# Reordering the head of an eight-core hybrid encoder block: unread products, weights by chunk, bias and halo products later, and the last 1/rms on ScalarE

## What was changed

- TensorE issues 26 products of the identity whose result (bank 7) nobody reads, in four places between the first transposes; the bias product moves behind the first transposes, and ScalarE's copy of it behind two squares.
- w_in is laid out so that each GLU chunk (its a and g columns) is a load of its own with its own semaphore; the loads of chunks 2 and 3 and of u are issued behind the halo's 1/rms. The halo's products move from ahead of chunk 2 to ahead of chunk 3.
- VectorE builds the conv weights (`cw`) right behind the first GLU chunk, not behind the gates of group 0. It scales the tiles of the next group later, and ScalarE squares them later. SyncE's loads of x 4 to 7 wait for the second chunk's weights.
- For the last tile, ScalarE takes a square root and VectorE a reciprocal and both scalings; before, GpSimd made 1/rms by a power, and ScalarE and VectorE scaled a half each.

```diff
-        win = win_f.rearrange("p (q c n) -> p q c n", q=4, c=8)
+        win_b = win_f[:, 0:8192].rearrange("p (k c n) -> p k c n", k=4, c=8)
+        win_v = win_f[:, 8192:12288].rearrange("p (c n) -> p c n", c=8)
+        win_u = win_f[:, 12288:16384].rearrange("p (c n) -> p c n", c=8)
...
-            sp.wait_ge(s["d_wb0"], 16)
+            sp.wait_ge(s["d_wb1"], 16)
             sp.wait_ge(s["a_sq1"], 4)
             for k in range(4):
                 load_x(4 + k)
...
             x_rsqrt(1)
-            load_win(1, 0, 4096, "d_wb0")
+            load_win(0, 2048, "d_wb0")
             x_rsqrt(2)
-            load_win(2, 0, 4096, "d_wb1")
+            load_win(2048, 4096, "d_wb1")
             x_rsqrt(3)
-            load_win(3, 0, 4096, "d_wu")
             x_rsqrt(4)
+            load_win(4096, 6144, "d_wb2")
+            load_win(6144, 8192, "d_wb3")
+            load_win(12288, 16384, "d_wu")
...
-            pe.wait_ge(s["d_bs"], 16)
-            pe.matmul(bank(6), lhsT=ones[0:1, :], rhs=bsrow[0:1, :], start=True, stop=True).then_inc(s["p_bs"], 1)
-            held[6] = (s["a_bs"], 1)
+            def keep_warm(n):
+
+                for _ in range(n):
+                    pe.matmul(bank(7), lhsT=identb, rhs=identb.unsqueeze(1).broadcast_to([128, 4, 128]), start=True, stop=True)
...
+            keep_warm(5)
             transposes(0, 0)
+
+            pe.wait_ge(s["d_bs"], 16)
+            pe.matmul(bank(6), lhsT=ones[0:1, :], rhs=bsrow[0:1, :], start=True, stop=True).then_inc(s["p_bs"], 1)
+            held[6] = (s["a_bs"], 1)
+            keep_warm(9)
             transposes(1, 1)
+            keep_warm(8)
+            transposes(2, 0)
+            keep_warm(4)
             z_v_half(0, 0)
-            transposes(2, 0)
             z_v_half(1, 0)
...
                     for k in range(4):
-                        if k == 2:
+                        if k == 3:
                             z_halo()
-                        if k == 3:
 
                             pe.wait_ge(s["v_ones"], 1)
                             pe.wait_ge(s["v_wst"], 2)
...
             x_square(0)
-            act.wait_ge(s["p_bs"], 1)
-            act.copy(out=bsb, in_=bank(6).rearrange("p (h i) -> p h i", h=4)).then_inc(s["a_bs"], 1)
             x_square(1)
             evacuate(0, 0)
             x_square(2)
             evacuate(1, 1)
+            act.wait_ge(s["p_bs"], 1)
+            act.copy(out=bsb, in_=bank(6).rearrange("p (h i) -> p h i", h=4)).then_inc(s["a_bs"], 1)
             x_square(3)
...
                         tanh(glu_of(0, k), ZB_BANKS[k][0])
-                        if k >= 2:
-                            x_square(2 * k)
-                            x_square(2 * k + 1)
+                    x_square(4)
+                    x_square(5)
...
                     gelu_u(i, h)
+                    if i == 0 and h == 0:
+                        x_square(6)
+                        x_square(7)
...
             for j in range(4):
+                if j == 2:
+                    act.wait_ge(s["a_sq3"], 1)
+                    act.activation(out=std, in_=ss3[:, 0:1], func=AF.Sqrt, scale=1.0).then_inc(s["a_std"], 1)
                 y_square(NT - 4 + j)
-            act.wait_ge(s["v_og"], 1)
-            act.wait_ge(s["g_r3"], NT)
-            act.activation(out=ot[3][:, 512:1024], in_=ot[3][:, 512:1024], func=AF.Identity,
-                           scale=r3[:, NT - 1:NT]).then_inc(s["a_oh"], 1)
-            act.wait_ge(s["a_oh"], 1)
+            act.wait_ge(s["a_lh"], 1)
+            act.wait_ge(s["v_eps"], 1)
+            act.wait_ge(s["a_std"], 1)
+            act.activation(out=std, in_=ss3h, func=AF.Sqrt, scale=1.0, bias=ss3e).then_inc(s["a_std"], 1)
+            act.wait_ge(s["v_out"], NT + 1)
             act.dma_start(out=y_v[:, NT - 1, 512:1024], in_=ot[3][:, 512:1024]).then_inc(s["d_yh"], 16)
...
+                dve.wait_ge(s["a_sq3"], NT)
+                dve.tensor_scalar(out=ss3e, in0=ss3[:, t:t + 1], scalar1=RMS_EPS, scalar2=1.0, op0=ALU.add,
+                                  op1=ALU.mult).then_inc(s["v_eps"], 1)
+                output(NT - 2)
+                dve.wait_ge(s["a_std"], 2)
+                dve.reciprocal(out=r3[:, t:t + 1], in_=std).then_inc(s["v_r3"], 1)
...
+                for lo in (0, 512):
+                    dve.scalar_tensor_tensor(out=ot[3][:, lo:lo + 512], in0=xres[:, t, lo:lo + 512], scalar=r3[:, t:t + 1],
+                                             in1=g3row[:, lo:lo + 512], op0=ALU.mult, op1=ALU.mult).then_inc(s["v_out"], 1)
...
                 v_normal(4 * i + 1)
-                if i == 0:
-                    glu(glu_of(0, 0), ZB_BANKS[0][1])
                 v_stats(4 * i + 3)
                 v_normal(4 * i + 2)
                 v_normal(4 * i + 3)
                 if i == 0:
+                    glu(glu_of(0, 0), ZB_BANKS[0][1])
+
+                    id_b = cpk[:, C_ID32:C_ID32 + 32].unsqueeze(1).broadcast_to([128, 16 * QUADS, 32])
+                    cw_b = cpk[:, C_CWQ:C_CWQ + 16 * QUADS].unsqueeze(2).broadcast_to([128, 16 * QUADS, 32])
+                    dve.scalar_tensor_tensor(out=cw[:], in0=cw_b, scalar=0.5, in1=id_b, op0=ALU.mult, op1=ALU.mult).then_inc(
+                        s["v_cw"], 1)
                     glu(glu_of(0, 1), ZB_BANKS[1][1])
                     dve.wait_ge(s["d_wst"], 16)
...
+                    glu(glu_of(0, 2), ZB_BANKS[2][1])
                     dve.wait_ge(s["a_thh"], 1)
                     dve.wait_ge(s["p_zh"], 1)
                     dve.scalar_tensor_tensor(out=hsth, in0=sigh, scalar=1.0, in1=bank(7, 128), op0=ALU.add,
                                              op1=ALU.mult).then_inc(s["v_gluh"], 1)
-                    glu(glu_of(0, 2), ZB_BANKS[2][1])
...
+                    glu(glu_of(0, 3), ZB_BANKS[3][1])
                     xs_tile(4)
-                    glu(glu_of(0, 3), ZB_BANKS[3][1])
-                    xs_tile(5)
...
                     gate_u(i, h)
-                    if i == 0 and h < 2:
-                        xs_tile(6 + h)
+                    if i == 0 and h == 0:
+                        xs_tile(5)
+                    elif i == 0 and h == 1:
+                        xs_tile(6)
+                        xs_tile(7)
```

More of the change, by code:

```diff
@@ L40 @@
 SEMS = (
-    "d_cpk", "d_g1", "d_xh", "d_x0", "d_x1", "d_x2", "d_x3", "d_wb0", "d_wb1", "d_wv0", "d_wv1", "d_wu", "d_wst", "d_bs", "d_wout",
+    "d_cpk", "d_g1", "d_xh", "d_x0", "d_x1", "d_x2", "d_x3", "d_wb0", "d_wb1", "d_wb2", "d_wb3", "d_wv0", "d_wv1", "d_wu", "d_wst", "d_bs", "d_wout",
     "d_g2", "d_g3", "d_wa_0", "d_wa_1", "d_wb_0", "d_wb_1", "d_wm", "d_wd_0", "d_wd_1", "d_hsth", "d_hst0", "d_hst1", "d_hst2", "d_hst3", "d_hs0", "d_hs1",
     "d_T0", "d_T1", "d_y0", "d_y1", "d_y2", "d_y3", "d_yh",
-    "a_warm", "a_bs", "a_sq1", "a_T", "a_gv", "a_gu", "a_th", "a_thh", "a_cT", "a_cn", "a_si", "a_sq2", "a_sl", "a_sq3", "a_lh", "a_oh",
+    "a_warm", "a_bs", "a_sq1", "a_T", "a_gv", "a_gu", "a_th", "a_thh", "a_cT", "a_cn", "a_si", "a_sq2", "a_sl", "a_sq3", "a_lh", "a_std",
     "v_small", "v_grow", "v_cw", "v_wst", "v_ones", "v_bias", "v_xs", "v_glu", "v_gluh", "v_vst", "v_vn", "v_tmp", "v_ya", "v_cst",
-    "v_res", "v_act", "v_acc", "v_lh", "v_og", "v_out",
+    "v_res", "v_act", "v_acc", "v_lh", "v_eps", "v_r3", "v_out",
     "p_T", "p_g", "p_bs", "p_rs", "p_zh", "p_zb", "p_zv", "p_sp", "p_zu", "p_cv", "p_E1", "p_E2", "p_F", "p_gu", "p_dn", "p_lh",
@@ L182, in build_program @@
         ss3h = stats[:, 221:222]
+        ss3e = stats[:, 222:223]
+        std = stats[:, 223:224]
         HALO_N = 4
@@ L360, in y_rsqrt @@
                 rsqrt(r3[:, t:t + 1], ss3[:, t:t + 1], RMS_EPS, "g_r3")
[L362 to L371, removed]
             def load_gate_up(p):
@@ L391, in load_down, with load_win @@
                 gp.dma_start(out=wdb[b][:, 0:1024 * n], in_=wd_d[:, f0:f0 + 1024 * n]).then_inc(s[f"d_wd_{b}"], 16)
-            def load_win(q, lo, hi, done):
-                lo, hi = 4096 * q + lo, 4096 * q + hi
+            def load_win(lo, hi, done):
                 gp.dma_start(out=win_f[:, lo:hi], in_=win_d[:, lo:hi]).then_inc(s[done], 16)
@@ L399, in pool_program @@
             gp.wait_ge(s["d_x0"], 16)
-            load_win(0, 0, 2048, "d_wv0")
+            load_win(8192, 10240, "d_wv0")
             x_rsqrt(0)
-            load_win(0, 2048, 4096, "d_wv1")
+            load_win(10240, 12288, "d_wv1")
             x_rsqrt(1)
-            load_win(1, 0, 4096, "d_wb0")
+            load_win(0, 2048, "d_wb0")
             x_rsqrt(2)
-            load_win(2, 0, 4096, "d_wb1")
+            load_win(2048, 4096, "d_wb1")
             x_rsqrt(3)
-            load_win(3, 0, 4096, "d_wu")
             x_rsqrt(4)
+            load_win(4096, 6144, "d_wb2")
+            load_win(6144, 8192, "d_wb3")
+            load_win(12288, 16384, "d_wu")
             for i in range(NG):
@@ L441, in pool_program @@
                 y_rsqrt(t)
-            y_rsqrt_last()
```

(39 more changed lines are left out.)

## The program it belongs to

```python
xn = rms_norm(h, norm1_g)
z = jnp.einsum('bsd,de->bse', xn, w_in)            # 1024 -> 2048: u, v, a, g of 512 each
z_a, z_b = z[..., :1024], z[..., 1024:]
y_a = gmlp_spatial_gating(z_a, ...)                # gelu; u * (W_s LN(v) + b_s), blocks of 128
y_b = conformer_conv_module(z_b, ...)              # a * sigmoid(g), causal depthwise conv of 31, LN, silu
h = h + jnp.einsum('bse,ed->bsd', jnp.concatenate([y_a, y_b], -1), w_out)
h = h + swiglu(rms_norm(h, norm2_g), w_gate, w_up, w_down)   # hidden 2816
return rms_norm(h, final_norm_g)
```

## Where the time went without the edit

| | |
|---|---|
| time, median of 3 runs (lowest to highest) | 710.26 us (710.01 to 713.25) |
| the profiled execution: time | 711.45 us |
| its span, slowest core (all cores) | 709.9 us (702.9 to 709.9) |
| TensorE busy | 681.6 us, 96% |
| VectorE, ScalarE, GpSimd busy | 308.5, 183.3, 96.2 us |

### Its profile

One profiled execution on the slowest core, in us unless ns is written; L12 is line 12 of the kernel. 1 busy time (PEld: TensorE's weight loads), 2 busy tenths in 40 slices (PEclk: granted clock), 3 DMA queues, 4 the chain that ended last, 5 costly groups with the idle time before them and its releaser, 6 DMA issues.

```text
span 709.9 us, 11019 instructions; the slowest of 8 cores (702.9 to 709.9 us)
## 1 busy us (share of the span) xinstructions
PE 681.6 (96%) x3632; PEld 317.5 (45%) x3696; DVE 308.5 (43%) x371; ACT 183.3 (26%) x301; POOL 96.2 (14%) x216
## 2 busy tenths in 40 slices
PE   4998999999999999999999999999999999999995
PEld 1543544543544544444444444444444444444442
DVE  2477266265464254523323233233333333356535
ACT  4442553553353341111111111111111111123213
POOL 2322233233202310100100000100010000011102
PEclk9999999999999999999999999999999999999998
DMA  8988994397179754391640000730016300022212
GB/s 193 180 209 148 139 230 78 81 164 120 47 126 151 102 82 84 85 160 37 92 87 0 1 1 0 119 60 1 0 18 103 60 0 1 1 90 90 118 60 118
DMA packets 52184, 61.00 MB, mean 86 GB/s; under 512 B 32002, under 2 KB 42370, under 8 KB 51108
## 3 DMA queue, kind: packets, MB, share of 16 engines
q1 hardware_dynamic: 46340, 36.45, 22.7%
q0 software_dynamic: 5648, 23.60, 21.1%
q10 hardware_dynamic: 144, 0.26, 0.1%
HBM read 66.03 MB, written 10.52 MB: 108 GB/s over the span
## 4 chain that ended last, share of the span: by engine, by line
PE 77%; DMA 14%; issue 2%; SPq 2%; DVE 2%; ACT 1%; POOL 1%; POOLq 0%; DVEq 0%; ACTq 0%
PE psall L591 43%; PE psall L604 19%; DMA h_scratch<-arena 4%; PE psall L573 4%; PE psall L529 4%; DMA arena<-arena 4%; PE psall L471 2%; PE psall L619 2%; DMA arena<-w_in 2%; DMA arena<-x 2%; DMA arena<-h_scratch 2%; SPq L253 1%; PE psall L544 1%; PE psall L516 1%; DMA arena<-bsb 1%
## 5 line engine op out<-in xcount | busy, mean ns | idle before, releaser
L591 PE MATMUL psall<-arena 128*128 128x512 bf16 x1379 | 314.3, 379 | 2.6 <-DMA arena<-w_up 0.7
L591 PEld LDWEIGHTS psall<-arena 128*128 128x128 bf16 x1408 | 137.5, 98 | 167.2 <-issue 2.0
L604 PE MATMUL psall<-arena 128*128 128x512 bf16 x627 | 148.5, 379 | 0.7
L983 DVE TENSOR_TENSOR arena<-arena,psall 128x512 bf16<-128x512 f32 x88 | 60.5, 688 | 191.5 <-PE psall L591 183.6
L812 ACT ACTIVATE arena<-psall 128x512 f32<-128x512 f32 x88 | 52.2, 595 | 315.9 <-PE psall L591 315.9
L989 DVE TENSOR_TENSOR arena<-arena,psall 128x1024 f32<-128x1024 f32 x72 | 88.0, 1222 | 84.1 <-PE psall L604 84.1
L604 PEld LDWEIGHTS psall<-arena 128*128 128x128 bf16 x640 | 62.5, 98 | 75.8 <-issue 0.5
L729 ACT ACTIVATE arena<-arena 128x1024 bf16<-128x1024 f32 (+2 forms) x50 | 52.0, 1040 | 104.1 <-DVE arena L975 43.6
L332 POOL TENSOR_SCALAR arena<-arena 128x1 f32<-128x1 f32 (+1 forms) x80 | 23.8, 298 | 274.4 <-ACT arena L729 206.5
L471 PE MATMUL psall<-arena 128*128 128x512 bf16 x248 | 56.1, 379 | 0.4
L573 PE MATMUL psall<-arena 128*128 128x512 bf16 x251 | 55.6, 379 | 0.3
(11 more groups left out here) (72 smaller groups left out, 316.5 us busy)
## 6 DMA issues: line engine op xcount, KB each, us to landing
arena<-h_scratch SPq DMA_DIRECT2D x32, 270.0 KB, 8.3
arena<-x SPq DMA_DIRECT2D x16, 512.0 KB, 10.2
y<-arena SPq DMA_DIRECT2D x15, 512.0 KB, 2.6
arena<-w_gate POOLq DMA_DIRECT2D x9, 512.0 KB, 8.5
arena<-w_up POOLq DMA_DIRECT2D x9, 512.0 KB, 12.6
arena<-w_in POOLq DMA_DIRECT2D x3, 1024.0 KB, 18.5
arena<-w_down POOLq DMA_DIRECT2D x3, 1024.0 KB, 8.8
arena<-w_down POOLq DMA_DIRECT2D x2, 1280.0 KB, 19.6
```

The costliest lines, as they stand in the source:

```text
L591: ins = pe.matmul(bank(bk), lhsT=wt[:, 1024 * c + 128 * dc:1024 * c + 128 * dc + 128], rhs=hnT[g][:, dc, :], start=(dc == 0), stop=(dc == 7))
L604: ins = pe.matmul(bank(bk + hf), lhsT=actT[ui % 2][:, c, 128 * j:128 * j + 128], rhs=wdb[p % 2][:, 1024 * c + 512 * hf:1024 * c + 512 * hf ...
L983: dve.tensor_tensor(out=actT[ui % 2][:, c, :], in0=sl[m % 2], in1=bank(PU_BANKS[m % 2]), op=ALU.mult).then_inc(s["v_act"], 1)
```

## Timing with the edit

Change in run time: +0.52%.

The changed kernel takes 714.31 us (median of 12 runs, 712.58 to 715.44); the kernel before, in the same session, 710.21 us. The ratio is 1.0052, 95% interval 1.0042 to 1.0061: slower by half a per cent. The profiled execution took 712.58 us with a span of 710.7 us on its slowest core, core 3; it is the quickest of the 12, and the profiled execution of the kernel before, with 711.45 us, lies above its median, so the two traces together understate the loss.

A forecast was written before the change was run, and what follows sets the result against it. Landing of weights and x tiles bounds the first part, then TensorE until its convolution waits 2.39 us; -1.5 +2.5 +0.7 -0.8, about +0.9 us, was rounded to no change: 710.5 us, range 704.5 to 714.5.

The forecast's parts named there:

- An earlier head: Before the GLU: bias row off the chain ahead of squares and weight load, faster first value products; about 1.5 us gained.
- New waits in the GLU: TensorE's row sum before the last GLU chunk waits for conv weights, moved ahead of the halo's GLU; 2 to 3 us.
- Later scalings: Second group's transposes: two of VectorE's four scalings now stand behind the second gate; +0.7 us.
- The transposes, loads and convolution "about 2 us later": After the GLU: transposes, staged loads and convolution come about 2 us later, so the early gain is spent.
- The end: Last tile: loses GpSimd's 1.30 us power, but the store still waits for a last scaling, now VectorE's; about -0.8 us.
- The strongest other way: GLU starts early, conv weights fit slack, the convolution's 2.39 us wait goes, clock stays up; about 704.5 us; faster 0.33.

## Afterwards

### Why the forecast of no change came out too low in time

The forecast was 710.5 us, no change; measured were 714.31 us against 710.21 us, a ratio of 1.0052 (1.0042 to 1.0061). The time lies just inside the stated 704.5 to 714.5 us. The sum of the forecast weighed an earlier head against a slower GLU; the slower GLU came, the gain of the head did not.

**The main cause.** It is the new order of the GLU phase of group 0: conv weights on VectorE behind the first GLU chunk, the halo's products right ahead of the row sum, squares and scalings of the next group later. The kernel before with this order alone has a ratio of 1.0040 (1.0023 to 1.0057); the changed kernel with the old order in this phase and all the rest of the change has 0.9991 (0.9981 to 1.0001). The shorter end, 1.3 us or some 0.2%, stands in the second of these and not in the first. TensorE waits 0.77 us and 1.43 us that it did not wait before, and the loads of the shifted GLU values, for which the convolution waits, go out 30.0 us behind the end of the value products on every core, against 25.4 to 27.1 us before. With the conv weights alone moved back the ratio is still 1.0031 (1.0020 to 1.0042).

**A second part: the unread products, in this order only.** Without them the changed kernel falls from 1.0052 to 1.0031 (1.0018 to 1.0045). In the kernel before they alone make no difference, 1.0009 (0.9998 to 1.0020). The reason is slack. In the kernel before the value products ended between 27.1 and 28.6 us and the shifted loads were issued between 53.4 and 55.0 us; with the unread products there they ended between 26.6 and 28.8 us and the issue stood between 54.1 and 55.4 us. The chain of waits to the issue went through the landing of the next group's x on seven of eight cores of the kernel before, and on none of the changed kernel, where the issue follows the value products at a fixed 30.0 us. So in the new order a late head reaches that issue in full. The slack is no fixed floor: with the old order, unread products and loads by chunk together the issue stood between 54.1 and 57.3 us.

**Step by step.** Compared are the slowest cores of the two profiled executions.
- An earlier head, forecast at -1.5 us: wrong in sign on the cores that set the time. Nine unread products ahead of the second transposes took 4.02 us on four cores and 2.12 us on the other four, since TensorE had not yet come up to its higher rate on the first four. On the slowest core the value products end at 28.92 us against 27.96 us before, +1.0 us; on the early cores at 24.94 to 26.46 us, a gain that the slowest core doesn't have. The forecast took one rate for eight cores.
- New waits in the GLU, forecast at 2 to 3 us: right in size, and wrong in most of the reason. They are 0.77 and 1.43 us; from the end of the value products to the end of the last chunk it is 19.0 us (28.92 to 47.96) against 16.4 us (27.96 to 44.40), +2.6 us. The forecast put them down to the conv weights. With the conv weights moved back the two waits are still 0.77 and 0.98 us, so 1.75 of the 2.20 us come from the rest of the order: by the traces, from VectorE's first GLU product behind the last normalization, and from the halo's move to right ahead of the row sum, which the forecast did not count. That the size fits is luck.
- Later scalings, forecast at +0.7 us: right in kind, too small. From the last chunk to the issue of the shifted loads it is 11.0 us (47.96 to 58.93) against 9.7 us (44.40 to 54.12), +1.3 us.
- The transposes, loads and convolution "about 2 us later": the issue came 4.8 us later (58.93 against 54.12), which is the sum of the three. The second half of the convolution begins 2.9 us later (72.87 against 69.94), as it came 13.9 us behind the issue where it came 15.8 us behind it before, and ends 1.6 us later: it took 5.32 us before, at a granted clock of 0.77 to 0.81, and 3.95 us in the changed kernel, at 1.00.
- The end, forecast at -0.8 us: right in sign, and partly by luck. From TensorE's last product to the end it is 6.6 us against 7.9 us, -1.3 us. What the forecast reasoned about, GpSimd's power of 1.30 us replaced by ScalarE's root (0.29 us) and VectorE's reciprocal (0.16 us), with both scalings on VectorE, gives 0.5 us of it, up to the issue of the last store. The other 0.8 us lie between that issue and the end. The last two stores are now issued 0.67 us apart, before 0.16 us; whether that is the reason was not tested.
- The strongest other way, about 704.5 us, did not come. The earliest core spans are 702.8 to 704.5 us, but two cores of the kernel before ended there as well (702.9 and 703.2 us), and the two waits stand on every core, so the new work did not fit into slack even there. The slowest of eight cores counts.

The term that failed is the first one: the forecast had -1.5 + 2.5 + 0.7 = +1.7 us at the issue of the shifted loads, and with +1.0 us in place of -1.5 it would have had +4.2 of the measured +4.8 us. The measured terms do not add up to the loss in these two executions: +4.8 us at the issue, less 1.9 us until the second half of the convolution begins, less 1.4 us since that half ran at the higher clock, less 1.3 us at the end leave +0.2 us, where the spans differ by +0.8 us and the medians of all executions by 4.1 us. The profiled execution of the kernel before had its slowest core at the lower clock for a part of the convolution, that of the changed kernel had not. So the loss itself rests on the ratios, and the traces show where it arises.

**The clock adds to it.** The forecast had no term for the clock behind the new waits. Behind them some cores show TensorE at its lower level again. With the new order alone, on the slowest core, the chunk behind the 1.43 us wait took 5.05 us where the one before took 3.61 us (granted clock 0.58 from 44 to 48 us), and on the three cores where this happened the shifted loads go out 1.7 us later, 31.7 us behind the value products. Of the core spans of that kernel 34 of 64 have a mean granted clock of 0.995 or less, against 22 of 136 of the kernel before on the same chip, and such a core is the slowest in 8 of 8 executions against 7 of 17. In the changed kernel it is 23 of 96 spans, and the slowest core in 7 of 12 executions. No core of the profiled execution of the changed kernel has one, while the slowest core of the profiled execution of before has (0.994). How much of the 4.1 us is clock and how much is waiting was not measured apart. A part does not need the clock: with the conv weights moved back only 4 of 64 spans are at 0.995 or less, fewer than in the kernel before on the same chip (19 of 152), and 0.31% of loss is left. The Trainium skill, "TensorE: Matmul & The Clock Gate", section "What's actually happening", says that a gate passes half or all of the pulses of a 2.4 GHz clock according to how busy TensorE has been. The runs agree as to the two levels: with conv weights, squares and scalings all moved back (717.55 us), a granted clock of 0.50 stood behind a wait of 3.58 us, and the chunk behind it took 5.33 us.

**What stays open.** Why four cores came up to the higher rate near 11 us and four between 16 and 18 us, after the same instructions, no trace here shows. Which cores end late changes from one execution to the next. The parts of the new order were not taken apart beyond the conv weights: the halo's place and VectorE's first GLU product were not moved alone, and moving the squares and scalings back with the conv weights made a new wait. The loads by chunk and the late bias product were not tried alone.

### What to carry to other kernels

Moving work into idle time of one engine is worth what the next consumer's wait says, not what the idle time says: here the 4.42 us conv weights went into VectorE's gaps, and 0.45 us of TensorE's 1.43 us wait behind them were theirs. The rest of that wait was a round trip that another move had made: products whose result must leave its bank by way of two other engines stood right ahead of the next user of that bank. Before a head is made faster, look for what else holds the point that it feeds: here the landing of the next x held the issue of the shifted loads near 54 us, so the head had little to win, and an order without that slack made the issue follow every delay of the head. Products that nobody reads stand ahead of the work that they were to help, and where TensorE was still at its lower rate nine of them cost 4.02 us in place of 2.12 us; with eight cores, the unlucky ones set the time. And compare more than one execution: the two profiled here differ by 0.8 us, the medians by 4.1 us.

### What the runs showed of the hardware

- The rise of TensorE's rate at the start differs between cores of one execution by some 6 us: the bias product took 1.24 us on one core and 2.07 us on another at 10 to 11 us of the span. The granted clock of the profile reads 1.00 for both in this stretch, so there the rate is read from the durations.
- Waits of only 0.77 and 1.43 us, with a chunk (3.61 us) and products of 32 columns (1.75 us) between them, were followed by the lower rate on three of eight cores in the changed kernel without unread products and on three in the kernel with the new order alone; in the changed kernel, which has the same waits, on none of the profiled execution.
- With the last two stores of 256 KB issued 0.16 us apart the span ended 3.0 to 3.2 us behind the second issue; with 0.67 us between them, in another kernel, 2.3 to 2.6 us behind it.
- One power of GpSimd on one element per partition took 1.30 us at the very end, where the 80 powers before it took 0.58 us in the mean.
